# A hybrid decoder layer on eight cores: the products of a core's own rows in plain float32 on two column halves of TensorE

## The chip, the cores and the metric

One Trainium2 chip, eight cores, one launch. Every core runs the same program on its own 64 of the 512 positions and writes its own 64 rows of the result; there is no exchange between cores. The metric is the device time of the slowest core in microseconds (us).

## What is computed

```python
u = rms_norm(h, norm1_g[l])
z = u @ w_in[l]
q, k, v, xl, gl = jnp.split(z, splits, axis=-1)          # 512 columns each
q, k = partial_rope(q, ...), partial_rope(k, ...)
attn = dilated_attention(q, k, v).reshape(B, S, ATTN_WIDTH)
lru = rg_lru_branch(xl, gl, conv_w[l], ..., lru_lambda[l])
mixed = jnp.concatenate([rms_norm(attn, attn_out_g[l]), rms_norm(lru, lru_out_g[l])], axis=-1)
h = h + mixed @ w_out[l]
u = rms_norm(h, norm2_g[l])
f = jnp.square(jax.nn.relu(u @ w_mlp_up[l]))             # 1024 x 4096
h = h + f @ w_mlp_down[l]                                # 4096 x 1024
return rms_norm(h, final_g)
```

Everything is float32; the model width is 1024, the sequence 512, the depth 1.

## The kernel before

**Own rows and other rows.** Keys (k), values (v) and the input of the recurrence (xl) are needed for the positions before a core's own ones too: keys and values for three tiles of 128 rows, xl for all 512 positions. Queries (q), the gate input (gl), the output projection and the whole MLP are needed for the 64 own rows only.

**The weight stream.** All weights lie in one tensor `w_stream` of 46 units, each 128 x 2048 floats. SyncE's queue (SP) loads them in the order of their use by `load_unit(n)`, one instruction a unit: K (units 0, 1), Q (2, 3), GL (4, 5), XL (6, 7), V (8, 9), the output projection (10 to 13), then the MLP's 16 panels of two units each (14 to 45): up 0, up 1, up 2, down 0, up 3, down 1 and so on to down 7. A panel of up is the 1024 x 512 weights of 512 hidden columns, a panel of down the 512 x 1024 weights that lead from them. The last unit comes in two halves. SP executes in order: a load that waits holds back all loads behind it. `raw_slot(n)` says into which buffer a unit goes. There are 11 raw buffers: three of their own, and eight in places that other tensors leave in the course of the kernel (`place`). Before a unit overwrites an earlier one, `load_unit` waits until that one has been split (`lo_done`).

**The split.** TensorE has a one-pass format, f32r (`float32r`), and plain float32, which the trace shows as two instructions a product. The kernel before makes two f32r parts of each weight: ScalarE (ACT) copies the raw unit rounded into `w_hi` (`split_hi`, L675), VectorE (DVE) subtracts, `w_lo` = raw - `w_hi` (`split_lo`, L912). There are four buffers of each (`SLOTS`), and a split waits until TensorE has released the unit four before it (`wait_unit_released`). The activations are split in the same way.

**The products.** `three_passes` (L352 to L354) multiplies hi by hi, hi by lo and lo by hi for K, XL and V. `own_passes` (L359, L360) serves the own rows: the stationary operand has 128 columns, 64 for the hi part of the own activations and 64 for their lo part, and it is multiplied by 512 columns of `w_hi` and then of `w_lo`. So the two halves of the partitions of a PSUM bank hold two sums, which are added later: by a product with `sel` (`turn_own`, `turn_z`, `add_row_halves`), and at the end by a copy and an addition (L884, L1153, L1156).

**The order of work.** TensorE runs: K for three tiles, Q, GL, four steps of XL with gates, key turns and scores between, three steps of V with the turns of the probabilities, the weighted values, the output projection (`output(0)` for the recurrent branch, `output(1)` for attention), some turns that lead to `u2`, the normalised own rows, and the panels of the MLP. In the code each step ends with an increment of `step_done` (K 3 steps, Q, GL, XL 4, V 3: 12 in all), and the first unit of a pair is released at half of its last step (`unit_used`). In the MLP a panel of up is 8 products of 512 columns (`up`), with four small products for the panel before in the middle (`turn_up`); a panel of down is 8 products too, two for each of its four blocks of 128 rows (`down`). After each panel of up ACT evacuates it (L855), applies ReLU (L860) and squares (L862, L866), and DVE makes the lo part of `f` (`f_lo`, L1140).

The lines that set when a load may start:

```python
if before is not None:
    sp.wait_ge(lo_done, 2 * (before + 1))
...
elif RAW_COLUMNS <= raw_slot(n) < RAW_ROWS:
    sp.wait_ge(step_done, STEP_V + raw_slot(n) - RAW_COLUMNS)
```

Of the kernel before, what the change touches and what calls it, by code (L numbers as in the profile page):

```python
# [19 lines left out]
P = 128  # L20
# [14 lines left out]
RAW_OWN, RAW_KEYS, RAW_COLUMNS, RAW_ROWS, RAW_SLOTS = 3, 4, 5, 9, 11  # L35
# [31 lines left out]
def unit_parts(n):  # L67

    return 2 if n >= UNITS - 3 else 1
# [10 lines left out]
def layer_kernel(nc, x_rows, x_own, w_stream, params_in, gate_w_in, norm1_g, final_g,  # L80
# [5 lines left out]
    with ctx:  # L86
# [7 lines left out]
        w_hi = [sb(f"w_hi{s}", [P, UNIT], f32r) for s in range(SLOTS)]  # L94
        w_lo = [sb(f"w_lo{s}", [P, UNIT], f32r) for s in range(SLOTS)]
# [22 lines left out]
        def place(name, width, *tenants):  # L118

            given = []  # L120
            for group in tenants:
# [16 lines left out]
        u_own, raw_own = place("own_columns", UNIT, [("u_own", [P, KB, 2 * OWN], f32r)], [(f"raw{RAW_OWN}", [P, UNIT])])  # L138

        xs, normed, raw_rows0, raw_rows1, gate_r, gate_i, decay_a, mix, branch_sq, u2, h, y_out, z_rows, relu, f_full, h_gained = place(  # L140
# [4 lines left out]
            [("mix", [P, KB, 2 * OWN], f32r), ("branch_sq", [P, KB, 2, OWN])],  # L145
            [("u2", [P, KB, 2 * OWN], f32r), ("h", [P, D_MODEL]), ("y_out", [P, D_MODEL]), ("z_rows", [P, 2, COLS]),
             ("relu", [P, 2, 4 * OWN]), ("f_full", [P, 2, 4 * OWN]), ("h_gained", [P, KB, OWN])])
# [3 lines left out]
            [("f", [P, D_FF // P, 2 * OWN], f32r)])  # L151
# [3 lines left out]
        raw += [raw_own, raw_keys, *raw_columns, raw_rows0, raw_rows1]  # L155

# [36 lines left out]
        lru_hi, att_hi, lru_ready, att_ready = sem("lru_hi"), sem("att_hi"), sem("lru_ready"), sem("att_ready")  # L193
        out_done, att_scaled, out_evac = sem("out_done"), sem("att_scaled"), sem("out_evac")
        h_summed, h_ready, h_sq_done, rstd2_ready = sem("h_summed"), sem("h_ready"), sem("h_sq_done"), sem("rstd2_ready")
        h_turned, h_gain_done, u2_hi_done, u2_ready = sem("h_turned"), sem("h_gain_done"), sem("u2_hi_done"), sem("u2_ready")
        up_done, z_evac, sel_done, relu_done = sem("up_done"), sem("z_evac"), sem("sel_done"), sem("relu_done")
        f_hi_done, squared, f_ready, down_done = sem("f_hi_done"), sem("squared"), sem("f_ready"), sem("down_done")
# [25 lines left out]
        def _(sp):  # L224
# [3 lines left out]
            def load_unit(n):  # L228
                before = raw_previous(n)
                if before is not None:  # L230
                    sp.wait_ge(lo_done, 2 * (before + 1))
# [7 lines left out]
                elif raw_slot(n) >= RAW_ROWS:  # L239
                    sp.wait_ge(row_normed, TILES)  # L240
# [109 lines left out]
        def _(pe):  # L350
# [5 lines left out]
            def own_passes(dst, act, n, cols, first, last):  # L356
# [895 lines left out]
```

## Time and profile before

| | us |
|---|---|
| median of 3 runs | 212.94 (211.13 to 214.66) |
| span of the slowest core, 1, in the profiled execution | 210.3 |
| spans of all cores | 206.8 to 210.3 |
| PE, DVE, ACT busy in it | 189.4, 163.2, 147.0 |
| moved by DMA | 53.01 MB, on average 252 GB/s |

The profile is one execution, seen on its slowest core. PE is TensorE's matmuls, PEld its weight loads, SPq the queue of loads. Matmuls are pipelined: the time from the start of one to the start of the next is what one costs in a stream, and its own duration is longer. The median of the runs lies 2.6 us above the profiled span; the profiled execution has no other time of its own beside that span.

### The profile page before, as it was taken

The page shows a single profiled execution, that of the slowest core. Times are in us where ns is not written, and L with a number is a line of the kernel's source. Part 1 is how long each engine was busy: PE and PEld are TensorE (multiplying, and loading weights), DVE is VectorE, ACT ScalarE, POOL GpSimd, SP SyncE. Part 2 cuts the span into 40 slices and gives each one's busy share as a digit, 9 for nine tenths or more (in the row PEclk, how much of TensorE's full clock was granted, in tenths as well). Part 3 has the DMA queues.
Part 4 walks back from the last instruction along what each step waited for, and adds up shares of the span by engine and source line. Part 5 has one row for each costly group of instructions (what it writes and reads, how often), then busy time and mean ns, then how long its engine had stood idle before and what let it go on. Part 6 is the DMA issues. An engine that isn't in the chain of part 4 may idle for free. (4 is left out here: it accounts for less than half of the span.)

```text
span 210.3 us, 2424 instructions; the slowest of 8 cores (206.8 to 210.3 us)
## 1 busy us (share of the span) xinstructions
PE 189.4 (90%) x878; PEld 150.4 (72%) x878; DVE 163.2 (78%) x174; ACT 147.0 (70%) x177; POOL 39.9 (19%) x52
## 2 busy tenths in 40 slices
PE   8299999989999999999799993999999999999930
PEld 8298888868776767888688873768886868776720
DVE  0138697789978959969895693879899999999560
ACT  2258886775163687985886474898899999997231
POOL 1102829998200000000042044000000000000001
PEclk9859999999999999999979996699999999998896
DMA  5999999999240546859959939999999999996002
GB/s 144 238 348 342 338 313 307 321 343 343 92 171 30 203 159 240 234 204 327 304 182 314 277 87 290 335 305 295 324 321 344 352 346 343 352 336 227 0 0 51
DMA packets 8414, 53.01 MB, mean 252 GB/s; under 512 B 1105, under 2 KB 1233, under 8 KB 2642
## 3 DMA queue, kind: packets, MB, share of 16 engines
q1 hardware_dynamic: 7794, 51.65, 75.1%
q0 software_dynamic: 320, 1.05, 1.7%
q10 hardware_dynamic: 288, 0.16, 0.3%
q8 instruction: 7, 0.11, 0.2%
q14 instruction: 5, 0.04, 0.1%
HBM read 52.59 MB, written 0.26 MB: 251 GB/s over the span
## 5 line engine op out<-in xcount | busy, mean ns | idle before, releaser
L912 DVE TENSOR_TENSOR w_lo<-raw,w_hi 128x2048 fp32r<-128x2048 f32 (+1 forms) x53 | 104.6, 2006 | 11.8 <-ACT w_hi L675 11.6
L675 ACT ACTIVATE w_hi<-raw 128x2048 fp32r<-128x2048 f32 (+1 forms) x53 | 87.6, 1681 | 7.1 <-PE ps L360 2.3
L359 PE MATMUL ps<-w_hi,u 128*128 128x512 f32 x64 | 27.5, 429 | 1.5 <-DVE w_lo L912 1.5
L359 PE MATMUL ps<-w_hi,f 128*128 128x512 f32 x64 | 26.8, 418 | 0.0
L360 PE MATMUL ps<-w_lo,f 128*128 128x512 f32 x64 | 26.1, 408 | 0.0
L360 PE MATMUL ps<-w_lo,u 128*128 128x512 f32 x64 | 26.1, 408 | 0.0
L352 PE MATMUL ps<-w_hi,u 128*128 128x512 f32 x48 | 20.0, 416 | 0.0
L339 POOL TENSOR_TENSOR sum_sq<-sum_sq 128x1 f32<-128x1 f32 (+1 forms) x2 | 2.5, 1258 | 87.7 <-ACT z_att L889 76.2
L354 PE MATMUL ps<-w_hi,u 128*128 128x512 f32 x48 | 18.9, 393 | 0.0
L353 PE MATMUL ps<-w_lo,u 128*128 128x512 f32 x48 | 18.7, 390 | 0.0
L285 POOL TENSOR_TENSOR rstd<-mean_sq,minus_half 128x1 f32<-128x1 f32 (+1 forms) x8 | 8.2, 1027 | 54.7 <-DVE mean_sq L1023 54.2
L359 PEld LDWEIGHTS ps<-w_hi,u 128*128 128x128 f32 x64 | 12.8, 199 | 6.1 <-issue 3.0
L359 PEld LDWEIGHTS ps<-w_hi,f 128*128 128x128 f32 x64 | 12.6, 197 | 5.7 <-issue 1.6
L360 PEld LDWEIGHTS ps<-w_lo,f 128*128 128x128 f32 x64 | 12.6, 197 | 2.7
L360 PEld LDWEIGHTS ps<-w_lo,u 128*128 128x128 f32 x64 | 12.7, 199 | 2.4
L352 PE MATMUL ps<-u,w_hi 128*128 128x512 f32 x32 | 13.3, 415 | 0.6 <-DVE w_lo L912 0.6
L591 PE MATMUL ps<-ones 128*128 128x128 f32 x74 | 12.3, 340 | 1.0 <-POOL ones L280 1.0
L354 PE MATMUL ps<-u,w_lo 128*128 128x512 f32 x32 | 12.7, 395 | 0.0
L353 PE MATMUL ps<-u,w_hi 128*128 128x512 f32 x32 | 12.6, 395 | 0.0
L591 PEld LDWEIGHTS ps<-ones 128*128 128x128 f32 x74 | 11.9, 255 | 1.0 <-POOL ones L280 1.0
L920 DVE SCALAR_TENSOR_TENSOR normed<-xs,rstd,gain 128x1024 f32<-128x1024 f32 x4 | 5.1, 1278 | 9.6 <-DMA gain<-norm_g_dram 9.6
L305 POOL TENSOR_SCALAR hidden<-mask,params 128x512 f32<-128x512 f32 x4 | 11.7, 2945 | 3.8 <-DMA mask<-pad_mask_dram 3.8
(149 smaller groups left out, 308.2 us busy)
## 6 DMA issues: line engine op xcount, KB each, us to landing
raw<-w_stream_dram SPq DMA_DIRECT2D x45, 1024.0 KB, 9.5
xs<-x_rows_dram SPq DMA_DIRECT2D x4, 512.0 KB, 13.1
raw<-w_stream_dram SPq DMA_DIRECT2D x2, 512.0 KB, 16.2
gain<-norm_g_dram SPq DMA_DIRECT2D x1, 512.0 KB, 8.4
gate_w<-gate_w_dram POOLq DMA_DIRECT2D x1, 512.0 KB, 6.7
xo<-x_own_dram SPq DMA_DIRECT2D x1, 512.0 KB, 6.6
mask<-pad_mask_dram POOLq DMA_DIRECT2D x1, 256.0 KB, 6.1
out_rows_dram<-y_out SPq DMA_DIRECT2D x2, 128.0 KB, 2.4
```

The lines of the kernel that those rows point to most:

```text
L285: pool.tensor_tensor(rstd[0:rows, col:col + 1], mean_sq[0:rows, col:col + 1], minus_half[0:rows, :], ALU.pow)\
L305: pool.tensor_scalar(hidden[:, c, :], mask[:, :], params[:, PAR_CONV_B + c:PAR_CONV_B + c + 1], None, ALU.mult)\
L339: then(pool.tensor_tensor(sum_sq[0:rows, col:col + 1], sum_sq[0:rows, col:col + 1], sum_sq[0:rows, col + 1:col + 2], ALU.add))
L352: pe.matmul(dst, a_hi, b_hi, start=first, stop=False)
L353: pe.matmul(dst, a_hi, b_lo, start=False, stop=False)
L354: return pe.matmul(dst, a_lo, b_hi, start=False, stop=last)
L359: pe.matmul(dst, act, w_hi[s][:, cols], start=first, stop=False)
L360: return pe.matmul(dst, act, w_lo[s][:, cols], start=False, stop=last)
L591: pe.matmul(bank(b, P), ones[:, :], ones[:, :], start=True, stop=True)
L675: act.activation(w_hi[n % SLOTS][:, part], raw[raw_slot(n)][:, part], ACT.Copy).then_inc(hi_done, 2 // halves)
L912: dve.tensor_tensor(w_lo[s][:, part], raw[raw_slot(n)][:, part], w_hi[s][:, part].bitcast(f32), ALU.subtract)\
L920: dve.scalar_tensor_tensor(normed[:, n % 2, :], xs[:, t, :], rstd[:, t:t + 1], gain[:, :], ALU.mult, ALU.mult)\
```

## The change

The products of the own rows no longer use split parts. `own_half` multiplies plain float32 activations of 64 columns by the raw unit as it was loaded, one plain float32 product of 512 columns in place of two f32r passes. The output takes 64 partitions. Blocks of the contraction with an even number (`kb % 2 == 0`) sum in partitions 0 to 63, which are the first 64 columns of the array, odd ones in partitions 64 to 127; the two sums are added where the hi and lo sums were added before. For Q, GL and up the half changes with every product; in `output` and `down` two products in a row (`hf` 0 and 1) use the same half.

Only K, XL and V are still split: `SPLIT_UNITS`, 6 units of 46. ACT's and DVE's other splits, the lo parts of the own activations (`branch_lo`, `u2_lo`, `f_lo`) and the second squares (L866) are gone. TensorE waits for the raw unit of an own product to land (`wait_raw`).

The `w_hi` and `w_lo` buffers share their places with eight more raw buffers, 11 to 18 (`RAW_HALVES`): Q and GL land in 15 to 18, which are the places of the third and fourth pair, so the split of XL's units waits for Q's and GL's steps. From unit 14 on the units go round through 17 buffers. The rules of `load_unit` are new: units whose buffer was not used by a unit before take the branch `elif n >= UNIT_OUT`. For unit 10 `raw_slot` is 2, so `last_split` is 8, (2 - 11) // 2 % 2 is 1, and the wait is `wait_unit_released(sp, 9)`, which is `step_done` of at least 12.

```diff
-RAW_OWN, RAW_KEYS, RAW_COLUMNS, RAW_ROWS, RAW_SLOTS = 3, 4, 5, 9, 11
+RAW_OWN, RAW_KEYS, RAW_COLUMNS, RAW_ROWS, RAW_HALVES, RAW_SLOTS = 3, 4, 5, 9, 11, 19
...
+    if n < UNIT_Q:
+        return n
     if n < UNIT_XL:
-        return n % RAW_OWN
+        return RAW_HALVES + 2 + n
     if n < UNIT_V:
         return RAW_ROWS + n - UNIT_XL
     if n < UNIT_V + 4:
         return n - UNIT_V
-    return (0, 1, 5, 4, 6, 2, 7, 3, 8)[(n - UNIT_V - 4) % 9]
+    if n < UNIT_OUT + 4:
+        return n - UNIT_OUT - 2
+    return (15, 16, 17, 18, 4, 5, 6, 7, 8, 11, 12, 13, 14, 2, 3, 0, 1)[(n - UNIT_OUT - 4) % 17]
+
+
+SPLIT_UNITS = (UNIT_K, UNIT_K + 1, UNIT_XL, UNIT_XL + 1, UNIT_V, UNIT_V + 1)
...
             def load_unit(n):
                 before = raw_previous(n)
-                if before is not None:
-                    sp.wait_ge(lo_done, 2 * (before + 1))
+                if before in SPLIT_UNITS:
+                    sp.wait_ge(lo_done, 2 * (SPLIT_UNITS.index(before) + 1))
+                elif before is not None and raw_slot(n) < RAW_HALVES:
+                    wait_unit_released(sp, before)
+                elif n >= UNIT_OUT:
+                    last_split = UNIT_XL + 2 if raw_slot(n) < RAW_HALVES + 4 else UNIT_XL
+                    wait_unit_released(sp, last_split + (raw_slot(n) - RAW_HALVES) // 2 % 2)
+                    if before is not None and before >= UNIT_OUT:
+                        wait_unit_released(sp, before)
                 elif raw_slot(n) == RAW_OWN:
                     sp.wait_ge(step_done, STEP_GL + 1)
...
-            def own_passes(dst, act, n, cols, first, last):
-
-                s = n % SLOTS
-                pe.matmul(dst, act, w_hi[s][:, cols], start=first, stop=False)
-                return pe.matmul(dst, act, w_lo[s][:, cols], start=False, stop=last)
+            def own_half(b, e, act, n, cols, first, last):
+
+                return pe.matmul(bank(b)[e * OWN:(e + 1) * OWN, :], act, raw[raw_slot(n)][:, cols], start=first, stop=last)
...
+            def wait_raw(n):
+                pe.wait_ge(raw_in[raw_slot(n)], 16 * (raw_uses(n) + 1))
...
-                    last = own_passes(bank(s % 4), u_own[:, kb, :], n, slice(k * COLS, (k + 1) * COLS), kb == 0, kb == KB - 1)
+                    last = own_half(s % 4, kb % 2, u_own[:, kb, :], n, slice(k * COLS, (k + 1) * COLS), kb < 2, kb >= KB - 2)
...
                     for hf in range(2):
-                        last = own_passes(bank(DOWN_BANKS[hf]), f[:, kb, :], n, slice((2 * k + hf) * COLS, (2 * k + hf + 1) * COLS),
-                                          False, kb == D_FF // P - 1)
+                        last = own_half(DOWN_BANKS[hf], kb % 2, f[:, kb, :], n, slice((2 * k + hf) * COLS, (2 * k + hf + 1) * COLS),
+                                        kb == 1, kb >= D_FF // P - 2)
...
             def split_hi(n, halves=1, which=(0, 1)):
 
                 act.wait_ge(raw_in[raw_slot(n)], 16 * (raw_uses(n) + 1))
-                if n >= SLOTS:
-                    wait_unit_released(act, n - SLOTS)
+                if n == UNIT_XL:
+                    act.wait_ge(step_done, STEP_Q + 1)
+                elif n == UNIT_XL + 1:
+                    act.wait_ge(step_done, STEP_GL + 1)
+                elif n >= UNIT_V:
+                    wait_unit_released(act, UNIT_K + n - UNIT_V)
...
+            for j in range(FF_PANELS):
+                evacuate_up(j)
+                activate(j)
```

The order of SyncE's queue before, from unit 2 on to the load of `xo` (`raw` is a unit's buffer; `row_normed`, `lo_done`, `step_done`, `scores_done` are the semaphores waited for):

```order
L242 DMA raw<-w_stream_dram 128x2048
L242 DMA raw<-w_stream_dram 128x2048 [waits lo_done] x3
L242 DMA raw<-w_stream_dram 128x2048 [waits row_normed] x2
L242 DMA raw<-w_stream_dram 128x2048 [waits lo_done] x3
L242 DMA raw<-w_stream_dram 128x2048 [waits step_done]
L242 DMA raw<-w_stream_dram 128x2048 [waits lo_done] x2
L242 DMA raw<-w_stream_dram 128x2048 [waits step_done]
L242 DMA raw<-w_stream_dram 128x2048 [waits scores_done]
L242 DMA raw<-w_stream_dram 128x2048 [waits step_done]
L242 DMA raw<-w_stream_dram 128x2048 [waits lo_done]
```

The same queue in the changed kernel, from unit 2 on:

```order
L257 DMA raw<-w_stream_dram 128x2048 x4
L257 DMA raw<-w_stream_dram 128x2048 [waits row_normed] x2
L257 DMA raw<-w_stream_dram 128x2048 [waits lo_done] x2
L257 DMA raw<-w_stream_dram 128x2048 [waits step_done]
L257 DMA raw<-w_stream_dram 128x2048 [waits unit_used]
L257 DMA raw<-w_stream_dram 128x2048 [waits lo_done] x2
L257 DMA raw<-w_stream_dram 128x2048 [waits unit_used] x2
L257 DMA raw<-w_stream_dram 128x2048 [waits step_done] x2
```

Units 2 to 5 wait for nothing now; unit 10, the ninth load of this piece, waits for `step_done` (the value 12) where it waited for a split (`lo_done`). Units 11 to 45 stand behind it.

ScalarE before, between the evacuations of K and the second split of V (`raw_in9`, `raw_in10` are the landings of XL's units):

```order
L711 ACTIVATE k_rows<-ps 128x512 [waits step_done]
L675 ACTIVATE w_hi<-raw 128x2048 [waits step_done,raw_in2]
L675 ACTIVATE w_hi<-raw 128x2048 [waits unit_used,raw_in9]
L711 ACTIVATE q_rows<-ps 128x512 [waits step_done]
L675 ACTIVATE w_hi<-raw 128x2048 [waits step_done,raw_in10]
L711 ACTIVATE gl_rows<-ps 128x512 [waits step_done]
L675 ACTIVATE w_hi<-raw 128x2048 [waits unit_used,raw_in0]
```

and in the changed kernel:

```order
L726 ACTIVATE k_rows<-ps 128x512 [waits step_done]
L692 ACTIVATE w_hi<-raw 128x2048 [waits step_done,raw_in9]
L726 ACTIVATE q_rows<-ps 128x512 [waits step_done]
L692 ACTIVATE w_hi<-raw 128x2048 [waits step_done,raw_in10]
L726 ACTIVATE gl_rows<-ps 128x512 [waits step_done]
L692 ACTIVATE w_hi<-raw 128x2048 [waits unit_used,raw_in0]
```

The split of GL's unit is gone from the piece, and the split of XL's first unit, which waited for the middle of Q's step (`unit_used`), waits for its end; that of the second waits for the end of GL's step where it waited for Q's.

## Rows read from the trace of the kernel before

**Rows 1.** The cores: span and mean granted clock of TensorE.

```profile
core 1: 210.3 us, clock 0.943
...
die 0 (median of its cores): 208.7 us, clock 0.967
```

**Rows 2.** Stretches of core 1: length, busy PE, PEld, DVE, ACT, POOL, clock, DMA share, GB/s.

```profile
10.00:48.00 38.00, 36.41 (x179) 30.71 (x180) 28.67 (x23) 27.87 (x29) 23.40 (x21) 0.93 0.99 329
48.00:98.00 50.00, 49.92 (x222) 37.98 (x221) 42.75 (x76) 32.43 (x51) 5.29 (x15) 1.00 0.56 191
98.00:130.00 32.00, 27.17 (x151) 22.44 (x149) 24.62 (x32) 19.96 (x30) 9.00 (x5) 0.92 0.81 253
130.00:188.00 58.00, 56.51 (x252) 44.08 (x252) 53.65 (x31) 54.91 (x53) 0.00 (x0) 0.96 0.99 330
140.00:150.00 10.00, 10.00 (x45) 7.52 (x44) 9.08 (x5) 8.65 (x9) 0.00 (x0) 1.00 1.00 303
160.00:170.00 10.00, 9.51 (x44) 7.23 (x43) 10.00 (x8) 9.93 (x10) 0.00 (x0) 1.00 1.00 351
188.00:193.00 5.00, 5.00 (x22) 3.13 (x22) 4.97 (x6) 3.86 (x7) 0.00 (x0) 1.00 0.87 321
```

**Rows 3.** The DMA queue's own waits: total us, times, longest.

```profile
SPq L242 <- DVE w_lo L912: 117.4, 32, 13.9
```

**Rows 4.** The group of whole splits on VectorE: busy us, mean ns, idle before.

```profile
L912 DVE TENSOR_TENSOR w_lo<-raw,w_hi 128x2048 fp32r<-128x2048 f32 x39 | 88.1, 2289 | 11.2 <-ACT w_hi L675 11.0
```

**Rows 5.** PE's timeline: start us, us, instruction.

```profile
36.33 0.39 PE L359 MATMUL ps<-w_hi,u_own 128*128 128x512 f32 x1
...
43.52 0.39 PE L360 MATMUL ps<-w_lo,u_own 128*128 128x512 f32 x1
...
47.41 0.50 PE L352 MATMUL ps<-u,w_hi 128*128 128x512 f32 x1
...
56.80 1.02 PE L451 MATMUL ps<-hidden,gate_w 128*128 128x512 f32 x2
57.65 1.02 PE L452 MATMUL ps<-hidden,gate_w 128*128 128x512 f32 x2
...
96.56 0.39 PE L354 MATMUL ps<-w_hi,u 128*128 128x512 f32 x1
...
112.69 0.40 PE L360 MATMUL ps<-w_lo,mix 128*128 128x512 f32 x1
...
120.15 0.58 PE L359 MATMUL ps<-w_hi,u 128*128 128x512 f32 x1
...
149.88 0.39 PE L359 MATMUL ps<-w_hi,f 128*128 128x512 f32 x1
...
158.35 0.39 PE L359 MATMUL ps<-w_hi,f 128*128 128x512 f32 x1
```

**Rows 6.** Timeline of ScalarE and VectorE at the split of unit 7.

```profile
42.93 1.92 ACT L675 ACTIVATE w_hi<-raw 128x2048 fp32r<-128x2048 f32 x1 [0.51 <-issue]
...
44.95 2.40 DVE L912 TENSOR_TENSOR w_lo<-raw,w_hi 128x2048 fp32r<-128x2048 f32 x1 [0.62 <-ACT w_hi L675]
```

**Rows 7.** DMA issues (KB each, median us to landing), and the landings of raw.

```profile
raw<-w_stream_dram SPq DMA_DIRECT2D x45, 1024.0 KB, 9.5
...
out_rows_dram<-y_out SPq DMA_DIRECT2D x2, 128.0 KB, 2.4
...
DMA to landing us min/median/max: 5.9/9.6/17.0
```

**Rows 8.** Timeline after the last matmul.

```profile
201.84 0.69 DVE L1153 COPY z_rows<-ps 64x512 f32<-64x512 f32 x1 [4.31 <-PE ps L360]
...
206.77 1.36 SPq L266 DMA_DIRECT2D out_rows_dram<-y_out  x2
```

**Rows 9.** Two stretches of core 1 around a change of TensorE's clock; columns as in rows 2.

```profile
100.87:104.28 3.41, 2.25 (x14) 2.04 (x15) 2.88 (x10) 3.38 (x11) 0.00 (x0) 0.99 0.99 312
104.28:107.70 3.42, 3.42 (x10) 2.65 (x9) 3.39 (x3) 3.29 (x2) 1.57 (x1) 0.51 0.36 151
```

More of the change, by code:

```diff
@@ L150, in layer_kernel @@
             [("conv_in", [P, CB, SEQ + CONV_WIDTH - 1]), ("hidden", [P, CB, SEQ])],
[L151 removed]
+            [("f", [P, D_FF // P, OWN])])
         u, *raw_columns = place("columns", TILES * UNIT, [("u", [P, TILES, 2, KB, P], f32r)],
@@ L155, in layer_kernel @@
         raw += [raw_own, raw_keys, *raw_columns, raw_rows0, raw_rows1]
+        w_hi, w_lo = [], []
+        for s in range(SLOTS):
+            hi, lo, raw_hi, raw_lo = place(f"halves{s}", 2 * UNIT, [(f"w_hi{s}", [P, UNIT], f32r), (f"w_lo{s}", [P, UNIT], f32r)],
+                                           [(f"raw{RAW_HALVES + 2 * s}", [P, UNIT]), (f"raw{RAW_HALVES + 2 * s + 1}", [P, UNIT])])
+            w_hi.append(hi)
+            w_lo.append(lo)
+            raw += [raw_hi, raw_lo]
         banks = [ctx.enter_context(nc.psum_tensor(f"ps{n}", [P, 2 * COLS], f32)) for n in range(4)]
@@ L407, in lru_input @@
                     ws = slice(k * COLS + c * P, k * COLS + (c + 1) * P)
-                    last = three_passes(bank(s % 4), w_hi[n % SLOTS][:, ws], w_lo[n % SLOTS][:, ws],
+                    last = three_passes(bank(s % 4), w_hi[SPLIT_UNITS.index(n) % SLOTS][:, ws], w_lo[SPLIT_UNITS.index(n) % SLOTS][:, ws],
                                         u[:, :, 0, kb, :], u[:, :, 1, kb, :], kb == 0, kb == KB - 1)
@@ L514, in output @@
                     if k == 0:
-                        wait_unit(n)
+                        wait_raw(n)
                     for hf in range(2):
-                        last = own_passes(bank(into[hf]), mix[:, kb, :], n, slice((2 * k + hf) * COLS, (2 * k + hf + 1) * COLS),
-                                          i == 0, i == CB - 1)
+                        last = own_half(into[hf], i % 2, mix[:, kb, :], n, slice((2 * k + hf) * COLS, (2 * k + hf + 1) * COLS),
+                                        i < 2, i >= CB - 2)
                     if i == 1:
@@ L542, in up @@
             def up(j, i):
-                b = bank(UP_BANKS[j % 2])
                 if j >= 2:
@@ L567, in carry_h @@
                 for hf in range(2):
-                    pe.matmul(bank(DOWN_BANKS[hf]), ident[0:OWN, :], h[0:OWN, hf * COLS:(hf + 1) * COLS], start=True, stop=False)
+                    pe.matmul(bank(DOWN_BANKS[hf])[0:OWN, :], ident[0:OWN, 0:OWN], h[0:OWN, hf * COLS:(hf + 1) * COLS], start=True, stop=False)
             def down(j, i):
@@ L668, in split_hi @@
                 act.wait_ge(raw_in[raw_slot(n)], 16 * (raw_uses(n) + 1))
-                if n >= SLOTS:
-                    wait_unit_released(act, n - SLOTS)
+                if n == UNIT_XL:
[4 more added lines that the diff above has]
+                    wait_unit_released(act, UNIT_K + n - UNIT_V)
                 for e in which[:halves]:
-                    if n == UNITS - 1 and e:
-                        act.wait_ge(last_half_in, 16)
                     part = slice(e * UNIT // halves, (e + 1) * UNIT // halves)
-                    act.activation(w_hi[n % SLOTS][:, part], raw[raw_slot(n)][:, part], ACT.Copy).then_inc(hi_done, 2 // halves)
+                    act.activation(w_hi[SPLIT_UNITS.index(n) % SLOTS][:, part], raw[raw_slot(n)][:, part], ACT.Copy).then_inc(hi_done, 2 // halves)
             def row_sum(n):
@@ L834, in _ @@
                 act.activation(z_att[:, hf, :], bank(ATT_BANKS[hf]), ACT.Copy, scale=rstd[:, ATT:ATT + 1]).then_inc(att_scaled, 1)
-            split_hi(16, 2, (1,))
-            for hf in range(2):
-                act.wait_ge(h_gain_done, hf + 1)
-                act.activation(u2[:, 4 * hf:4 * hf + 4, 0:OWN], h_gained[:, 4 * hf:4 * hf + 4, :], ACT.Copy).then_inc(u2_hi_done, 1)
-            split_hi(17)
             for hf in range(2):
```

144 lines of the change are left out of this document (34 added, 110 removed).

## The prediction

> **What bounds the kernel now.** I read the cores first, then the table of stretches, the queue's waits, and TensorE's timeline where the change touches it. The slowest core is core 1 with 210.3 us; the median of its die is 208.7 [rows 1]. In the stretches the reader is to see two things [rows 2]. TensorE is busy in 49.92 of the 50 us from 48 to 98 and in 56.51 of the 58 us from 130 to 188. And the DMA engines are full (share 0.99) at 329 and 330 GB/s in two long stretches, 10 to 48 and 130 to 188, but carry only 191 GB/s from 48 to 98 and 253 from 98 to 130. There they are held back by the queue's waits: 117.4 us of 32 waits for a `w_lo` [rows 3].
>
> In the MLP a pair of one panel up and one down takes TensorE 158.35 - 149.88 = 8.5 us [rows 5]. VectorE needs 4 splits of 2.289 us for it, 9.2 us [rows 4], so the two are nearly level. A pair is four units. A unit is 1024 KB, 1.0486 MB [rows 7], so at 330 GB/s one takes 3.18 us and a pair 12.7 us. The stream is thus the slowest of the three. The kernel before ends in time only because the stream is far ahead when the MLP begins: it ends at about 193 [rows 2], where TensorE still has 8.8 us of work and ends at 201.8 [rows 8].
>
> **The change part by part.** I name the splits, the products, the wait on XL and the queue.
>
> *Splits removed.* 40 of 46 units are split no more, in the MLP 9.2 us of VectorE a pair. The work lay beside TensorE's; with it gone the stream is next in line, not TensorE. I cost the removal at nothing for the time.
>
> *Products.* Before, an own product of 512 columns is two f32r passes; the 32 passes of Q and GL start from 36.33 to 43.52, 0.232 us apart [rows 5], so a product costs 0.464. Plain float32 is seen in the gates: from 56.80 to 57.65 one product of 512 columns, shown as two instructions, takes 0.85 us [rows 5], or 0.427 an instruction. No row shows two products on different column halves. If they overlap wholly, a product costs 0.427 (a gain of 0.04); if not at all, 0.85 (a loss of 0.39). I take whole overlap where the half changes with every product (Q, GL, up): the two use different columns of the array and different partitions of the bank, and 0.427 is nearer to the row of what it replaces. Both ends stay for the rivals. With it Q and GL take 16 x 0.427 = 6.8 us, and with 0.4 for the last product, which has no partner, and 0.2 to drain they end at 43.8.
>
> In down and in the output projection two products in a row use the same half. The Trainium skill says in "TensorE: Matmul & The Clock Gate", Part 3, that products on different tiles run together but start in program order. By that rule each row block of down (two products) takes three instructions' time, 1.28 us, and a panel 5.1 instead of 3.4; no row here shows it. A pair would be 3.4 + 1.0 + 5.1 = 9.5 us, with 1.0 for the turns (what of 8.5 is not 32 passes of 0.232), still less than the stream's 12.7. That the page has such tiles run together at all is what lowers the chance of the first rival.
>
> *XL's wait.* The split of unit 7 may now start only when GL's step has ended. It has ACT 1.92 and DVE 2.40 us to go [rows 6]: 43.8 + 1.9 + 2.4 gives 48.2 with the handovers, where its lo part was ready at 44.95 + 2.40 = 47.35 and TensorE's next product started at 47.41 [rows 5]. Behind it stand all other steps of TensorE up to the end of V, and TensorE has no idle time there to absorb it [rows 2], so V ends 0.8 us later. V's last product starts at 96.56 and takes 0.39 [rows 5]: it ends at 96.95 before, and at 97.7 after. Range: 0 (the split is early enough) to 7 (no overlap, below).
>
> *The queue.* This is the term that decides. Unit 10 waits for `step_done` of 12, the end of V, and SyncE's queue runs in order, so units 10 to 45 all start behind it. Units 0 to 9 land by about 48 in both kernels: the stretch from 10 to 48 is full already and moves 38 x 329 = 12.5 MB [rows 2], the ten units have 10.5, and their order hardly changes. From there to 97.7 the queue of weights is idle. In that time the kernel before moves 50 x 191 = 9.6 MB, nine units, which are missing from the lead.
>
> After 97.7 there remain 36 units, 36 x 1.0486 = 37.7 MB, and `xo` with 0.5: 38.27 MB. The rate: 330 GB/s, since both long full stretches agree on it (329 and 330); the best and the worst ten microseconds in full load, 351 and 303, are the bounds [rows 2]. So 116.0 us, between 109.0 and 126.3. The start of it: a semaphore and an issue, 0.1, and the time that a transfer needs beside its bytes. A store of 128 KB lands 2.4 us after its issue, 2.0 more than its bytes take; the quickest unit landed in 5.9, 2.7 more than its bytes [rows 7]. I take 2.4. No buffer holds the stream back later: 17 buffers go round, and TensorE needs less than 12.7 us a pair.
>
> The Trainium skill says in "HBM Reference" that two neighbouring cores share a stack, with about 358 GB/s for each when both stream. The trace stays below it in every full stretch shown. By 358 the 38.27 MB would take 106.9 us and the time would be 220; the rows carry the sum instead.
>
> *The end.* When the last half unit has landed, TensorE has two products left, both on the same half: 4 x 0.427 + 0.2 = 1.9 us, or 3.6 at half clock. The granted clock did fall to 0.51, the lower of its two levels (1.2 of 2.4 GHz), after a stretch in which TensorE was busy in 2.25 of 3.41 us [rows 9], and waiting for each unit makes such stretches; so at most 1.7 more, which I leave to the range. After the last product comes the same tail as before: from 201.8 to the span's end, 8.5 us [rows 1, 8].
>
> The sum: 97.7 + 0.1 + 2.4 + 116.0 + 1.9 + 8.5 = 226.6 us of span. Seen from the kernel before: the stream ends at 216.2 instead of 193 (+23.2), and what follows it shrinks from 17.3 to 10.4 (-6.9), +16.3 on 210.3. The median of the runs lies 2.6 above the profiled span, which has no other time of its own; with the same distance the forecast is 229.
>
> **The rivals.**
>
> *TensorE becomes the bound, as the halves don't overlap.* Q and GL end at 36.33 + 32 x 0.427 = 50.0, the split of unit 7 ends at 54.4, and V ends 7 late, at 104. The output projection keeps pace with its units: unit 13 lands at 104 + 2.5 + 4 x 3.2 = 119.3, its last four products end 3.4 later, and the first product of the MLP follows 7.3 later, as now (120.15 behind the pass that starts at 112.69 and takes 0.2) [rows 5]: 130. In the MLP 128 products of 0.853 are 109.2; 8 turns of 1.0 and four plain products of 0.85 for the residual and the final gain make it 120.6. With the tail 259, so 262 for the median. For it: no row shows an overlap. Against it: the two halves touch different columns of the array and different partitions of the bank. An overlap of a third or less would already put TensorE level with the stream.
>
> *The stream is faster than before, and the result is no slower.* Place: the 36 units after V. Without the splits ACT and DVE no longer read and write 5 MB of the local memory for each unit (two reads and a write by one, one of each by the other), and if it was this that stretched the packets, the full stream could run faster than any stretch shows. For it: at the same full share the rate lies between 303 and 351 [rows 2]. Against it: with ACT busy 73% of the time (27.87 of 38) it is 329, with 95% (54.91 of 58) 330. To stay within 2% of 212.94, at 217.2 or below, the span must be 214.6, the stream must end at 204.2, and 38.27 MB in 104.0 us are 368 GB/s: that is where it decides. At 370 GB/s the time is 216.6; to be faster by 2% it would take over 400.
>
> *The stream runs at the rate of its best stretch.* 351 GB/s give 109.0 us and 222 in all. One of the two ten-microsecond stretches shows it, the long ones don't.
>
> *The wait is not what I read.* If unit 10 found its semaphore high long before V, units 10 to 13 would load from 48 on and the rest in the pace in which TensorE frees places, as now. The stream would end near 193, TensorE near its 201.8 plus 0.8, and the time would be 214: no change. The queue's order shows `step_done` before unit 10, and the code gives 12 for it, which nothing reaches before V's last product.
>
> **How the numbers follow.** The forecast, the stream behind V at 320 to 340 GB/s, has 0.74. The best stretch's rate has 0.10, no overlap 0.11, the faster stream 0.04 (of it 0.01 for faster by over 2%), and the misread wait 0.01. 2% is about what a measurement of this kernel tells from no change. The likeliest case is 229 us. Its own bounds are the rate and the clock at the end: 351 GB/s give 222; 303 give 240, which the mean over 116 us will hardly be; 318 GB/s with half clock at the end and another core that ends V one microsecond late give 236. I take 222 to 237, which leaves out no overlap and the last two cases. Slower has 0.95, no change 0.04, faster 0.01.
>
> **What would show it.** In the changed profile the GB/s row is near zero from about 48 to 98, the queue shows one wait of some 45 us or more for TensorE's values, the DMA share is 0.99 from 100 to 216, and TensorE waits for landings of `raw` in every panel; ACT and DVE are mostly idle. The starts of the products of Q lie 0.427 us apart in the mean of a product if the halves overlap, 0.85 if not. V ends near 97.7. The prediction is wrong if the stream moves weights between 50 and 95, if it keeps more than 360 GB/s over the MLP, or if TensorE is full there while the DMA share is below 0.9.

## The result and the profile after

The median is 228.69 us (228.13 to 228.83) against 213.8 for the kernel before on the same chip. Some executions of any kernel fall into a slower state, such as the 219.49 us among the four behind this 213.8, and so each ratio in this document is taken from the fast runs alone, while each median is that of all runs. The ratio is 1.077, 95% interval 1.071 to 1.084. In the profiled execution the slowest core is core 6, the others lie between 220.1 and 225.8:

```profile
core 6: 226.3 us, clock 0.893
```

The page's rows of 40 slices (5.66 us each) show the clock, the DMA share and the rate:

```profile
PEclk9959999999999999998558555799999999999796
DMA  6999999930000000019999999999999999999802
GB/s 157 233 329 329 352 321 323 356 136 0 1 1 0 3 0 0 0 39 327 275 337 343 362 320 355 351 345 327 361 342 349 337 350 346 295 337 348 330 0 48
```

Eight slices are empty where the kernel before moved 191 GB/s [rows 2]. The table of stretches, columns as in rows 2, gives the numbers:

```profile
48.00:98.00 50.00, 49.61 (x218) 37.84 (x217) 38.49 (x77) 27.14 (x45) 3.86 (x8) 1.00 0.01 2
...
104.00:130.00 26.00, 15.36 (x47) 5.75 (x46) 1.72 (x4) 2.75 (x7) 1.12 (x2) 0.61 1.01 328
130.00:188.00 58.00, 51.57 (x248) 26.74 (x249) 2.23 (x4) 9.56 (x20) 0.94 (x3) 0.88 0.99 344
...
212.00:214.00 2.00, 2.00 (x12) 0.89 (x9) 0.00 (x0) 0.00 (x0) 0.00 (x0) 0.97 0.91 371
214.00:216.00 2.00, 2.00 (x12) 0.82 (x11) 0.00 (x0) 0.00 (x0) 0.00 (x0) 1.00 0.06 20
```

The stream ends just after 214. The queue's waits name what held it, one wait for a product of V (L369):

```profile
SPq L257 <- PE ps L369: 65.0, 1, 65.0
```

Now to TensorE. Its timeline on core 6 (start, duration, instruction, idle before and releaser), from Q to the end, answers to rows 5:

```profile
37.86 7.09 PE L373 MATMUL ps<-raw,u_own 128*64 128x512 f32 x32
46.09 0.47 PE L367 MATMUL ps<-u,w_hi 128*128 128x512 f32 x1 [1.15 <-DVE w_lo L898]
...
49.48 0.50 PE L367 MATMUL ps<-u,w_hi 128*128 128x512 f32 x1 [0.39 <-DVE w_lo L898]
...
98.14 0.40 PE L369 MATMUL ps<-w_hi,u 128*128 128x512 f32 x1
...
113.97 6.63 PE L373 MATMUL ps<-raw,mix 128*64 128x512 f32 x16
136.43 3.67 PE L543 MATMUL ps<-consts,xo 64*128 64x64 f32 x16 [15.83 <-DMA xo<-x_own_dram]
...
147.33 5.37 PE L373 MATMUL ps<-raw,u 128*64 128x512 f32 x24
...
168.39 1.94 PE L373 MATMUL ps<-raw,u 128*64 128x512 f32 x8
170.16 3.65 PE L373 MATMUL ps<-raw,f 128*64 128x512 f32 x16
...
175.46 1.11 PE L481 MATMUL ps<-consts,z_rows 128*128 128x64 f32 x8
...
183.56 1.10 PE L481 MATMUL ps<-consts,z_rows 128*128 128x64 f32 x8
...
209.33 8.50 PE L373 MATMUL ps<-raw,f 128*64 128x512 f32 x32
```

Three things are to be seen. The 16 products of Q and GL, 32 instructions, take 7.09 us, 0.44 a product with the drain at the end: the halves overlap. A panel of down takes 3.65 us for its 8 products, so it overlaps as well, and a pair takes 183.56 - 175.46 = 8.1 us. And the MLP begins only at 147.33, since TensorE waited 15.83 us for `xo`, and from there it waits for nothing up to 217.87. The group of DMA issues says why `xo` was late:

```profile
raw<-w_stream_dram SPq DMA_DIRECT2D x45, 1024.0 KB, 27.0
...
xo<-x_own_dram SPq DMA_DIRECT2D x1, 512.0 KB, 31.0
```

It stands in the queue behind unit 19. In this kernel no unit from 10 on is loaded by V's end, so ten units are ahead of it; it is issued at 105.36 and lands at 136.4. Two paths thus end side by side: the stream at 214.1, after which two products are left, and TensorE's own path from `xo`. On the slowest core the second ends last, by 1.9 us (worked out below). On core 2, whose span is 225.8 us, it is the first, as the last panels wait for a landing:

```profile
213.20 4.31 PE L373 MATMUL ps<-raw,f 128*64 128x512 f32 x16 [1.21 <-DMA raw<-w_stream_dram]
```

The tail, from the first evacuation to the span's end, is what it was [rows 8]:

```profile
217.87 0.69 DVE L1087 COPY z_rows<-ps 64x512 f32<-64x512 f32 x1 [69.75 <-PE ps L373]
```

The profile alone can't say which of the two paths costs the 15 us. The theories for the experiments were: S, the empty queue until V's end costs the stream its lead, and the stream sets the end; X, the late `xo` and what follows it set the end; and on the products, that halves overlap only from one instruction to the next (program order) or run ahead of each other.

### The profile page after: what moved, and what is told of

It reads as the page before. It is cut to its first block, busy times and chain, and to the rows that moved or that the text cites. A ratio compares the mean times of both kernels' runs of the same rounds, so it can differ in the third digit from the quotient of the medians.

```text
span 226.3 us, 2228 instructions; the slowest of 8 cores (220.1 to 226.3 us)
## 1 busy us (share of the span) xinstructions
PE 190.7 (84%) x878; PEld 117.8 (52%) x878; DVE 68.0 (30%) x110; ACT 70.7 (31%) x122; POOL 28.3 (12%) x52
## 4 chain that ended last, share of the span: by engine, by line
PE 72%; DMA 18%; SPq 3%; DVE 2%; ACT 2%; issue 1%; POOLq 0%; POOL 0%; ACTq 0%; DVEq 0%
PE ps L373 29%; DMA xo<-x_own_dram 14%; PE ps L367 8%; PE ps L369 8%; PE ps L368 8%; PE ps L481 4%; DMA gain<-norm_g_dram 4%; PE ps L606 4%; SPq L257 3%; PE ps L394 2%; PE ps L543 2%; PE ps L467 2%; PE ps L468 2%; PE ps L491 1%; DVE w_lo L898 1%; PE ps L384 1%
## 5 line engine op out<-in xcount | busy, mean ns | idle before, releaser
L373 PE MATMUL ps<-raw,f 128*64 128x512 f32 x128 | 30.5, 620 | 0.0
L373 PE MATMUL ps<-raw,u 128*64 128x512 f32 x128 | 30.3, 598 | 0.0
L373 PEld LDWEIGHTS ps<-raw,f 128*64 128x64 f32 x128 | 11.4, 142 | 18.3 <-issue 18.0
L367 PE MATMUL ps<-w_hi,u 128*128 128x512 f32 x48 | 19.9, 415 | 0.0
L369 PE MATMUL ps<-w_hi,u 128*128 128x512 f32 x48 | 18.8, 392 | 0.0
L368 PE MATMUL ps<-w_lo,u 128*128 128x512 f32 x48 | 18.7, 389 | 0.0
L898 DVE TENSOR_TENSOR w_lo<-raw,w_hi 128x1024 fp32r<-128x1024 f32 (+1 forms) x8 | 14.0, 1758 | 9.2 <-ACT w_hi L692 9.2
L373 PEld LDWEIGHTS ps<-raw,u 128*64 128x64 f32 x128 | 9.5, 136 | 13.9 <-issue 13.5
L373 PE MATMUL ps<-raw,mix 128*64 128x512 f32 x32 | 12.9, 962 | 1.2 <-DMA raw<-w_stream_dram 1.2
L692 ACT ACTIVATE w_hi<-raw 128x1024 fp32r<-128x1024 f32 (+1 forms) x8 | 11.7, 1478 | 4.6 <-PE ps L373 4.1
L369 PE MATMUL ps<-u,w_lo 128*128 128x512 f32 x32 | 12.5, 391 | 0.0
L948 DVE SCALAR_TENSOR_TENSOR hidden<-conv_in,params,hidden 128x512 f32<-128x512 f32 x16 | 12.0, 751 | 0.5
## 6 DMA issues: line engine op xcount, KB each, us to landing
gate_w<-gate_w_dram POOLq DMA_DIRECT2D x1, 512.0 KB, 12.2
```

The lines of the kernel that those rows point to most:

```text
L367: pe.matmul(dst, a_hi, b_hi, start=first, stop=False)
L368: pe.matmul(dst, a_hi, b_lo, start=False, stop=False)
L369: return pe.matmul(dst, a_lo, b_hi, start=False, stop=last)
L373: return pe.matmul(bank(b)[e * OWN:(e + 1) * OWN, :], act, raw[raw_slot(n)][:, cols], start=first, stop=last)
L692: act.activation(w_hi[SPLIT_UNITS.index(n) % SLOTS][:, part], raw[raw_slot(n)][:, part], ACT.Copy).then_inc(hi_done, 2 // halves)
L898: dve.tensor_tensor(w_lo[s][:, part], raw[raw_slot(n)][:, part], w_hi[s][:, part].bitcast(f32), ALU.subtract)\
```

## Experiments

Times are medians; each is compared with the kernel before on the same chip. Version 1 is the kernel of experiment 1, and so on. The profiles are read on each version's slowest core unless another is named.

**1. `xo` earlier (e_xo).** The load is moved to behind unit 13:

```diff
-                if n == UNIT_MLP + 5:
+                if n == UNIT_OUT + 3:
                     sp.wait_ge(prob_turned, PAIRS)
                     sp.dma_start(xo[:, :], x_own).then_inc(xo_in, 16)
```

> The changed kernel with one edit: the load of xo is issued behind unit 13 instead of behind unit 19. Theory S (the weight stream, 36 units behind the end of V, sets the end): xo lands near 116 instead of 136, the MLP starts near 130 instead of 147, TensorE then waits for units, and the span shrinks only from 226.3 to what the stream allows, 214.2 + 1.9 + 8.5 = 224.6; median 225 to 228. Theory X (the 15.8 us in which TensorE waits for xo are on the path and nothing else is near it): the span shrinks by 10 to 16 us, median 212 to 218.

Measured: 228.61 us, ratio 1.082 (1.075 to 1.089), against 228.69 and 1.077 for the changed kernel. The MLP starts 21.45 us earlier (125.88 on core 3, 147.33 on core 6 before), and TensorE's timeline now shows a wait for a landing at nearly every unit, up to the last:

```profile
125.88 5.37 PE L373 MATMUL ps<-raw,u 128*64 128x512 f32 x24
...
201.38 1.94 PE L373 MATMUL ps<-raw,f 128*64 128x512 f32 x8 [1.53 <-DMA raw<-w_stream_dram]
204.59 1.94 PE L373 MATMUL ps<-raw,f 128*64 128x512 f32 x8 [1.27 <-DMA raw<-w_stream_dram]
...
214.00 4.30 PE L373 MATMUL ps<-raw,f 128*64 128x512 f32 x16 [0.94 <-DMA raw<-w_stream_dram]
```

The time does not move. X falls as the cause of the loss: with TensorE's MLP begun 21 us earlier the end is where the stream puts it.

**2. Unit 10 waits only if its buffer held split parts (e_rule).** The 19 buffers and the products stay.

```diff
-                elif n >= UNIT_OUT:
+                elif raw_slot(n) >= RAW_HALVES and n >= UNIT_OUT:
```

Units 10 to 13 use raw buffers 2, 3, 0 and 1, which never held split parts, so they no longer wait for V's end; the units that use the places of split parts still wait as in the change. Since the queue is in order, `xo` goes out earlier too.

> The changed kernel with one edit in load_unit: the branch of the shared places is taken only by units whose buffer is one of the eight new ones, so unit 10 waits for nothing and units 11 and 18 to 22 for the tenant of their own place. Theory S: units 10 to 19 load before V ends, the nine units of lead come back, the MLP starts near 122 and TensorE is the bound with 8.1 us a pair: span about 201, median about 203, against 213.8 of the kernel before and 228.7 of the changed one. Rival (the lead is not what counts, as a stream with less to do early is slower or held elsewhere): median above 215.

Measured: 202.39 us, ratio 0.955 (0.950 to 0.961), and once more on another chip (e_rule2) a ratio of 0.950 (0.943 to 0.958).

> The version that waits only for buffers of split units once more, on the same chip as the one with the swapped buffers, for the comparison: 202.4 us.

On that chip the kernel before took 216.45 us, 4.2 more than on the first, and this one 205.26, 2.9 more. The profile is that of the first run of this version. The stretch that was empty, and TensorE from just after the start of the MLP to its last product:

```profile
48.00:98.00 50.00, 49.92 (x224) 38.35 (x224) 38.45 (x76) 27.06 (x47) 2.18 (x7) 1.00 0.62 207
```

```profile
122.00:193.00 71.00, 70.41 (x328) 29.41 (x326) 1.21 (x2) 13.72 (x29) 0.93 (x3) 0.98 0.84 294
```

TensorE has 70.41 of 71 us filled, and the stream has room (share 0.84). Version 1, measured on the chip of the 202.39 us, differs from it by the hold and by the place of `xo`, and takes 228.61. The one condition costs 26 us, and without it the change gains 4.5%.

**3. The hold without the change (e_hold13).** In the kernel before, unit 13 waits for V's end:

```diff
+                if n == UNIT_OUT + 3:
+                    sp.wait_ge(step_done, STEPS)
```

> The kernel before with one edit: unit 13 waits in the queue for the end of V, as unit 10 does in the changed kernel (three units later, since ScalarE splits units 10 to 12 ahead of V's end). Splits and f32r products stay. If the queue's wait is what costs, and not the plain float32 products, this kernel loses too: by the stream alone it ends at 97 + 2.4 + 35.1 MB at 330 GB/s = 206, with the last split, the last products and the tail 218, a median near 221; with xo held in the queue until about 122 the MLP starts about 11 us later and, at VectorE's 9.15 us a pair, the median is 224 to 226. If the wait costs nothing by itself: 213 to 215.

Measured: 230.82 us, ratio 1.085 (1.079 to 1.091), which on this chip's 212.24 us is 230.3. The direction is as expected, the size 4 to 6 us larger. The profile is read on core 0 (span 225.1 us). The first stretch shows the hold. The second comes behind TensorE's wait of 13.93 us for `xo`; in it the DMA share is 0.89, so the queue stood still for a part of it once more; that only 11 buffers are there is the likely reason, but not shown:

```profile
48.00:98.00 50.00, 50.00 (x220) 37.87 (x219) 42.84 (x79) 31.77 (x49) 7.96 (x20) 1.00 0.17 63
```

```profile
130.00:150.00 20.00, 16.61 (x77) 13.57 (x77) 12.11 (x12) 11.19 (x14) 4.99 (x3) 0.86 0.89 311
```

The MLP starts at 136.10 there, where about 131 was expected, 11 us behind the 120.15 of [rows 5]. These 5 us are about the size of the excess. The hold loses time with split parts as it does without them.

**4. A lead of four units (e_four).** Version 2, with unit 14 and all behind it held until V's end:

```diff
+                if n == UNIT_MLP:
+                    sp.wait_ge(step_done, STEPS)
```

> The version that waits only for buffers of split units, with one load held back: unit 14, and all behind it, waits for the end of V. Units 10 to 13 load before, so the stream is four units ahead of the changed kernel, where it was none. If the stream behind V sets the end (S), it ends four units of 3.15 us earlier than the changed kernel's 214.2, at 201.6, and TensorE, whose MLP can start near 133 behind the load of xo and needs 70.5 us for it, ends near 203.9; with the tail of 8.5 the span is 212.4 and the median about 215. If what counts is only that unit 10 (the output projection) is there in time and the rest has slack (O), the time stays near the 202.4 of the version without the hold. If the hold of all of them is a matter of the queue alone and four units are worth less than 3 us each (Q), it lies above 220.

Measured: 216.86 us, ratio 1.022 (1.019 to 1.025), 1.9 above S's number and 14 away from O's. Again `xo` is late and again the last unit is waited for:

```profile
122.75 3.67 PE L545 MATMUL ps<-consts,xo 64*128 64x64 f32 x16 [8.73 <-DMA xo<-x_own_dram]
...
201.19 5.10 PE L375 MATMUL ps<-raw,f 128*64 128x512 f32 x16 [2.69 <-DMA raw<-w_stream_dram]
```

With no unit, four, and all that the buffers take ahead, the times are 228.7, 216.9 and 202.4. They are from different chips, on which the kernel before differs by under 1%, and by the ratios 1.077 and 1.022 the step is the same. The first four units of lead are worth 11.8 us, 2.95 each, near the time of a unit at 344 GB/s (1.0486 MB, 3.05 us).

**5. XL's wait (e_xl).** XL and V exchange their buffers of split parts, so that XL's splits wait for K's steps, not for Q's and GL's:

```diff
+SPLIT_BUFFERS = (0, 1, 0, 1, 2, 3)
...
-                if n == UNIT_XL:
+                if n == UNIT_V:
                     act.wait_ge(step_done, STEP_Q + 1)
```

> The changed kernel with the buffers of split parts given to XL and V the other way round: XL's units use those that K leaves, V's those that share their place with Q's and GL's raw units, so XL's split waits for K's steps and no longer for Q's and GL's. Unit 10 waits for the end of V as before. If XL's wait costs what its rows show (TensorE waits 1.15 and 0.39 us in front of XL's first two steps), V ends 1.5 us earlier, and with the stream behind it the whole: about 227.1. If the wait only takes the place of another one there, or V's split now waits in its turn, no change: 228.7.

Measured: 227.78 us, ratio 1.074 (1.070 to 1.078). The intervals of this and of the changed kernel overlap widely, so the medians decide nothing. The traces can be compared on core 1, where Q starts at 36.30 in both. First the changed kernel (first products of XL's two units, last of V), then this one (first of XL, last of V):

```profile
44.89 0.47 PE L367 MATMUL ps<-u,w_hi 128*128 128x512 f32 x1 [1.50 <-DVE w_lo L898]
...
48.02 0.50 PE L367 MATMUL ps<-u,w_hi 128*128 128x512 f32 x1 [0.16 <-DVE w_lo L898]
...
96.69 0.40 PE L369 MATMUL ps<-w_hi,u 128*128 128x512 f32 x1
```

```profile
44.59 0.47 PE L368 MATMUL ps<-u,w_hi 128*128 128x512 f32 x1 [1.20 <-DVE w_lo L899]
...
96.15 0.40 PE L370 MATMUL ps<-w_hi,u 128*128 128x512 f32 x1
```

V ends 0.5 us earlier, not 1.5. Of the 1.50 us before XL's first product 1.20 remain, the wait before its second unit is gone, and only this half microsecond was the price of the shared place. What holds the split in the 1.20 us was not looked for.

**6. Both edits (e_both).** Version 2 with the exchange of version 5.

> The version that waits only for buffers of split units, with the buffers of XL and V swapped as well. TensorE is the bound all through, so what V's end gains is kept: 0.5 to 1.0 us below that version, about 201.7. Rival: units 14 to 17, whose buffers now wait for XL's or V's step in another order, or V's splits, take it back: no difference.

Measured: 217.77 us, ratio 1.000 (0.992 to 1.007), where version 2 has 0.950 on the same chip: 5% lost, and both outcomes that were written down missed. The exchange is to blame. It gives V the third and fourth pair, whose places are buffers 15 to 18, and those are the first four that the MLP's units use; unit 14 now waits for V's steps, and all loads behind it with it. The queue has a wait of 27.3 us for a product of V. The row of slices shows the empty queue of version 4 again, four slices of 5.3 us:

```profile
GB/s 159 227 346 337 314 325 329 328 337 342 45 178 22 200 0 0 0 0 200 280 308 343 335 348 338 335 354 343 335 352 340 337 357 351 340 318 283 215 0 51
```

So it repeats the finding of the case by accident: which buffer is first in the round decides when the stream may go on.

**7. Longer runs on one half (e_rows).** The changed kernel, with the half changing after four blocks of the contraction instead of each: Q, GL and up have 4 products in a row on a half, output and down 4 as well.

```diff
-                    last = own_half(s % 4, kb % 2, u_own[:, kb, :], n, slice(k * COLS, (k + 1) * COLS), kb < 2, kb >= KB - 2)
+                    last = own_half(s % 4, kb // 4, u_own[:, kb, :], n, slice(k * COLS, (k + 1) * COLS), kb % 4 == 0, kb % 4 == 3)
```

> The changed kernel with the half of the array chosen in longer runs: for Q, GL and up four blocks in a row in the first half and four in the second (was alternating), in the output and down two blocks, four products, in a row (was two products). The result is the same sum. If instructions on the two halves start in program order, overlap is left only where the half changes: a panel of up costs 6.4 instead of 3.4 us, one of down 6.4, a pair 14 instead of 8.1, Q and GL 12 instead of 7, and the median is 265 to 275. If each half runs ahead on its own, limited only by how many instructions the queue holds, the pair stays at 8.1 to 9 and the median at 228 to 236.

Measured: 248.68 us, ratio 1.175 (1.167 to 1.184), between the two numbers. Two turns (L481), a pair of panels apart, start 9.93 us from each other, against 8.1, and the instructions of two panels alternate where one run ends and the other begins:

```profile
176.13 1.10 PE L481 MATMUL ps<-consts,z_rows 128*128 128x64 f32 x8
177.16 2.36 PE L373 MATMUL ps<-raw,u 128*64 128x512 f32 x5
178.94 0.64 PE L373 MATMUL ps<-raw,f 128*64 128x512 f32 x1
179.36 0.59 PE L373 MATMUL ps<-raw,u 128*64 128x512 f32 x1
179.42 0.59 PE L373 MATMUL ps<-raw,f 128*64 128x512 f32 x1
...
186.06 1.10 PE L481 MATMUL ps<-consts,z_rows 128*128 128x64 f32 x8
```

All 8 instructions of this part of up (`u`) stand before those of down (`f`) in the program, yet the first of down starts at 178.94, ahead of three of them. So a half may start ahead of the other's queued instructions, but only by some: a run of two products is covered wholly (down, 3.65 us a panel), one of four in part. A pair of 9.93 us is still shorter than the stream's 12.2, and the time rises by 20 us all the same. The trace gives the reason. TensorE waits for `xo` as before, the MLP begins only at 149.03, and from there TensorE works without a wait for 88.5 us, where it took 70.5 in the changed kernel. Its own path sets the end now.

**8. Almost no partner (e_lone).** Version 2, with block 1 alone in the second half and all other blocks in the first:

```diff
-                    last = own_half(s % 4, kb % 2, u_own[:, kb, :], n, slice(k * COLS, (k + 1) * COLS), kb < 2, kb >= KB - 2)
+                    last = own_half(s % 4, int(kb == 1), u_own[:, kb, :], n, slice(k * COLS, (k + 1) * COLS), kb < 2, kb in (1, KB - 1))
```

> The version that waits only for buffers of split units (202.4 us), with only one block of the contraction (number 1) in the second column half and all others in the first, so that almost no product has a partner. It measures what the two halves buy, at a time when the stream is not the bound. If products on one half do not overlap at all (A): a panel of up is 7 x 0.853 and one of down 8 x 0.853, with 1.0 for the turns 13.8 us a pair in place of 8.1; Q and GL take 11.9 in place of 6.8, the last unit of the output projection 1.7 more, and the MLP ends at 121.9 + 5.1 + 1.7 + 8 x 13.8 + 2 = 241; with the tail 249.5, the median near 251. If the overlap comes from products on different banks or from consecutive instructions in general and the halves have no part in it (B), up to the stream's 12.7 us a pair and below: near 202 to 215.

Measured: 257.58 us, where the kernel before took 216.45 on that chip. From one panel's products to the same of the next pair it is 191.95 - 177.89 = 14.06 us:

```profile
177.89 3.65 PE L373 MATMUL ps<-raw,u 128*64 128x512 f32 x8
181.38 6.60 PE L373 MATMUL ps<-raw,f 128*64 128x512 f32 x15
...
191.95 3.65 PE L373 MATMUL ps<-raw,u 128*64 128x512 f32 x8
```

A is right: on one half 8 instructions take 3.5 us (177.89 to 181.38), in alternation 1.9. The halves buy 6 us a pair. The time lies 6.6 above the number: the MLP starts at 132.55 instead of 128.7, eight pairs are 0.26 longer each, 2.1 us, and the rest stays open on a chip on which the kernel before is slower too.

**9. Traffic of VectorE and ScalarE (e_busy).** Version 1 with work during the MLP whose result nothing reads:

```diff
+            for _ in range(56):
+                then(dve.tensor_tensor(spare..., consts_wide, consts_wide, ALU.subtract))
...
+                for r in range(5):
+                    act.activation(spare..., consts_wide, ACT.Copy).then_inc(spare_done, 1)
```

> The version with xo behind unit 13 (228.61, bound by the stream in every unit), with useless work added for VectorE (56 subtractions of 128 x 1024, back to back from the start of the MLP) and ScalarE (5 copies of 128 x 1024 in each panel of up); their inputs are constants, their output a buffer that nothing reads. If the splits of the kernel before slowed the packets by their traffic in the local memory (T), the stream of the MLP falls from about 340 back to about 330 GB/s, 33 MB take 3 us more, and the time is 231 to 232. If not (N), it stays at 228.6.

Measured: 228.9 us, ratio 1.076 (1.071 to 1.080); T asked for 231 to 232. The same stretch of version 1, then of this one:

```profile
130.00:188.00 58.00, 45.82 (x210) 16.51 (x206) 0.00 (x0) 8.62 (x19) 0.00 (x0) 1.00 1.00 346
```

```profile
130.00:188.00 58.00, 46.26 (x202) 18.14 (x200) 56.42 (x47) 34.13 (x43) 0.14 (x1) 0.94 1.00 344
```

VectorE filled to 97% and ScalarE to 59% go with 2 GB/s less in this stretch and no measurable loss of time. T falls for work of this kind; it reads a small area of constants, and not the buffers that are being loaded, so a cost of reading those is not excluded.

## Why the prediction was right, and where it was not

The mechanism held in the main: unit 10's wait for V's end empties the queue for 50 us, all later units stand behind it, and the stream fixes the earliest end. Versions 1, 2 and 4 show it from three sides. It did not hold to the last step: on the slowest core TensorE, late because of `xo`, ended 1.9 us behind the point that the stream allowed. The terms:

| term | predicted | measured, core 6 |
|---|---|---|
| end of V | 97.7 | 98.5 |
| start and transfer of 38.27 MB | 118.5 | 115.6 (98.5 to 214.1) |
| from the stream's end to the last product's | 1.9 | 3.8 |
| tail | 8.5 | 8.4 |
| span | 226.6 | 226.3 |
| median above the profiled span | 2.6 | 2.4 |

- **V's end.** On core 1, where Q starts as in rows 5, V ends at 96.69 + 0.40 = 97.1, 0.6 earlier than forecast: 0.15 us after the kernel before, for 0.8 forecast. The slowest core of the result is another, whose keys end 1.5 us later. The wait that was costed is nearly as costed: the first product of XL's second unit starts at 48.02 (experiment 5), for 48.2 forecast and 47.41 before [rows 5]. The premise that missed is that nothing behind it takes the 0.6 us back. V's end is only 0.15 later than before, so TensorE made up nearly 0.5 us between, without an idle stretch that could have absorbed it; how is not shown.
- **The rate.** 344 GB/s in the long stretch, not 330; over the whole stream, 38.27 MB in 115.6 less the start of 2.5 us, it is 338. The term was 2.9 us too long, within the bounds of 303 and 351 [rows 2]. The 330 was the mean of an uneven stretch. The kernel before carried 303 from 140 to 150 [rows 2], but on the same core from 150 to 188, with all splits running:

```profile
150.00:188.00 38.00, 36.51 (x170) 28.49 (x169) 37.24 (x23) 37.42 (x35) 0.00 (x0) 1.00 1.00 342
```

  The changed kernel carries 345 in the same 38 us on core 6. Over all eight cores the two kernels have 334 to 342 and 343 to 346 there. So little is left for the splits' traffic, which was the reason in the rival "the stream is faster than before", and experiment 9 speaks against it too. Why the stream is slower early in the MLP of the kernel before, and the small rest after it, stay open. That rival's decision point of 368 GB/s was not reached.
- **"TensorE waits for landings of `raw` in every panel" failed.** It waits for none in the MLP. The step that I left out is `xo`: I listed it as 0.5 MB of the stream, but did not see that it is issued behind unit 19 and needed before the MLP's first product. It shifts TensorE's start from 125.9 (version 1) to 147.33. From there TensorE needs 70.5 us and ends at 217.87, 1.9 us behind the 216.0 at which the stream would have let it end. In the table -2.9 for the stream stands against +0.8 for V's end and +1.9 for what follows the stream: they nearly cancel, and that part of the precision is luck. Version 1 has `xo` early and gains nothing, as its last products come behind a wait and take 4.30 us for 8.
- **Half clock.** I left at most 1.7 us for it to the range. The last two panels ran partly at it: 8.50 us for 16 products, where two panels of 3.42 would be 6.9. But it did not come from waiting for units: TensorE had been filled for over 60 us when the clock fell to its lower level, right behind four products with a single row (L384). On the profiled core of version 1 (core 3) the same four products leave the clock at 1.00, so what makes it fall there is not shown. In the output projection the granted clock was 0.51, there after waits:

```profile
106.00:120.00 14.00, 13.20 (x37) 4.72 (x34) 0.16 (x1) 0.00 (x0) 0.55 (x1) 0.51 0.99 307
...
136.00:147.00 11.00, 10.57 (x52) 9.54 (x52) 1.27 (x3) 0.00 (x0) 0.00 (x0) 0.64 1.00 353
...
209.00:211.00 2.00, 2.00 (x5) 0.55 (x6) 0.00 (x0) 0.00 (x0) 0.00 (x0) 0.50 1.00 422
```

  The middle one is the way from `xo` to the MLP, behind the wait of 15.83 us. It takes 10.9 us, against 7.4 in version 1 (118.46 to 125.88). By estimate these 3.5 us and the 1.6 of the last panels are what put TensorE behind the stream on core 6.

- **The halves.** Whole overlap in Q, GL and up was right (7.09 us for 6.8 forecast and the drain). A panel of down took 3.65 us, so it lost nothing by two products in a row either, and a pair is 8.1 us. The Trainium skill, "TensorE: Matmul & The Clock Gate", Part 3, has products on different tiles start in program order; by that a pair would have been 9.5. The trace disagrees for two products in a row, and in experiment 7, with four in a row, the pair is 9.93, with instructions of down ahead of earlier ones of up, so an order with a limited run ahead is what the runs show. It changed nothing for the time here, as the stream takes 12.2 us a pair, but in version 2, where TensorE is the bound, 1.4 us a pair would by estimate be 11 us.
- **The rivals.** "TensorE becomes the bound, as the halves don't overlap" was priced at 262. Experiment 8, in which they hardly do, measured 257.6 without the hold: the cost without overlap is real, and the condition of this rival was not met. The misread wait is excluded by the 65 us of one wait. The best stretch's rate of 351 would have given 222. The long stretch's 344 was nearer to it than to 330, but the mean of the whole stream, 338, was nearer to 330, and the later end of V and the late TensorE made up the difference.

## What to carry over

When loads go out on one in-order queue, read the new wait of each load as the wait of all behind it, and count in units how far the stream may run ahead of a stage that doesn't use its bandwidth: here a unit of lead was worth 3 us, and the whole lead 26, more than the 10 that the change gains without the hold. Write a condition for a shared place so that it applies to the units that use that place, and check each renumbering of buffers against the first unit behind the stage (it took back 5% in experiment 6). And follow each small load that shares the queue to its first reader: the late `xo` cost no measurable time only because the stream was nearly as late, and in experiment 7, by its trace, it let the 18 us of slower products through.

## What the hardware showed beyond expectation

Plain float32 products of 64 columns on the two column halves overlap wholly when the half changes at least every two products (0.427 us a product of 512 columns against 0.853 alone), in part with runs of four (a pair of 9.93 us), and hardly without a partner (14.06). The order is not strictly that of the program: three instructions of one half started behind a later one of the other. With all eight cores streaming, the DMA engines carried 343 to 346 GB/s from 150 to 188 in the changed kernel and 334 to 342 in the kernel before, and at the same share of 0.99 to 1.00 as little as 303 in ten microseconds: a full share does not fix the rate.
